# Sparse-attention units of two mixers: first outputs copied by ScalarE, rotated window keys one unit later, compressed values summed in PSUM

**Profile.** One profiled execution on the slowest core, in us unless ns is written; L12 is line 12 of the kernel. 1 busy time (PEld: TensorE's weight loads), 2 busy tenths in 40 slices (PEclk: granted clock), 3 DMA queues, 4 the chain that ended last, 5 costly groups with the idle time before them and its releaser, 6 DMA issues.

```text
span 2406.2 us, 34272 instructions
## 1 busy us (share of the span) xinstructions
PE 2341.2 (97%) x12320; PEld 1923.4 (80%) x12320; DVE 1415.5 (59%) x2367; ACT 1096.5 (46%) x1753; POOL 194.5 (8%) x165
## 2 busy tenths in 40 slices
PE   8999999999999999999999999999999999999998
PEld 6677888887888888888777888888867788888886
DVE  7867777436776677732648764334365777533434
ACT  5654444326886444432546553223154664422322
POOL 0520000000001000000310010000024001000002
PEclk9999999999999999999999999999999999999999
DMA  5113322232212232222220222222222112232222
GB/s 183 62 62 96 96 97 97 99 97 74 70 61 79 96 96 96 96 97 96 91 70 29 71 80 95 97 96 96 96 92 71 45 45 96 76 99 96 96 96 79
DMA packets 57412, 208.35 MB, mean 87 GB/s; under 512 B 6478, under 2 KB 6880, under 8 KB 56928
## 3 DMA queue, kind: packets, MB, share of 16 engines
q1 hardware_dynamic: 56736, 204.44, 25.8%
q0 software_dynamic: 576, 2.52, 0.3%
HBM read 204.84 MB, written 2.10 MB: 86 GB/s over the span
## 4 chain that ended last, share of the span: by engine, by line
PE 88%; DVE 6%; ACT 3%; DVEq 1%; issue 1%; POOL 0%; DMA 0%; SPq 0%; ACTq 0%; POOLq 0%
PE PS L1344 15%; PE PS L1346 15%; PE PS L1345 15%; PE PS L1381 9%; PE PS L1383 9%; PE PS L1382 9%; PE PS L1578 2%; PE PS L1566 1%; DVE WL L2055 1%; PE PS L1709 1%; PE PS L1476 1%; PE PS L1714 1%; PE PS L1455 1%; PE PS L1710 1%; PE PS L1452 1%
## 5 line engine op out<-in xcount | busy, mean ns | idle before, releaser
L1344 PE MATMUL PS<-HH,WH 128*128 128x512 f32 x1744 | 685.7, 393 | 4.9 <-DVE WL L2055 4.9
L2055 DVE TENSOR_TENSOR WL<-RAW,WH 128x1024 fp32r<-128x1024 f32 x357 | 452.4, 1267 | 389.2 <-ACT WH L710 387.8
L1346 PE MATMUL PS<-HH,WL 128*128 128x512 f32 x1744 | 679.5, 390 | 0.0
L1345 PE MATMUL PS<-HL,WH 128*128 128x512 f32 x1744 | 679.5, 390 | 0.0
L710 ACT ACTIVATE WH<-RAW 128x1024 fp32r<-128x1024 f32 x357 | 377.8, 1058 | 644.0 <-PE PS L1383 398.2
L1344 PEld LDWEIGHTS PS<-HH,WH 128*128 128x128 f32 x1744 | 327.8, 188 | 78.6 <-DVE WL L2055 6.7
L1346 PEld LDWEIGHTS PS<-HH,WL 128*128 128x128 f32 x1744 | 327.6, 188 | 69.1
L1345 PEld LDWEIGHTS PS<-HL,WH 128*128 128x128 f32 x1744 | 328.0, 188 | 67.2 <-issue 1.2
L1381 PE MATMUL PS<-MH,WH 128*128 128x512 f32 x864 | 337.1, 390 | 0.0
L1383 PE MATMUL PS<-MH,WL 128*128 128x512 f32 x864 | 336.2, 389 | 0.0
L1382 PE MATMUL PS<-ML,WH 128*128 128x512 f32 x864 | 336.1, 389 | 0.0
(11 more groups left out here) (372 smaller groups left out, 2876.4 us busy)
## 6 DMA issues: line engine op xcount, KB each, us to landing
RAW<-wstream SPq DMA_DIRECT2D x376, 512.0 KB, 3.3
X<-xt SPq DMA_DIRECT2D x4, 512.0 KB, 7.1
W<-cmp_w POOLq DMA_DIRECT2D x2, 1024.0 KB, 5.1
out<-X SPq DMA_DIRECT2D x8, 256.0 KB, 2.0
TAB<-tables SPq DMA_DIRECT2D x1, 1807.5 KB, 8.8
WS<-spatial_w SPq DMA_DIRECT2D x1, 512.0 KB, 8.2
BS<-spatial_b SPq DMA_DIRECT2D x1, 256.0 KB, 8.8
PW<-pool_w POOLq DMA_DIRECT2D x2, 128.0 KB, 2.3
```

The source lines that it names most:

```text
L1344: pe.matmul(PS[:, bank, :], WH[:, b, w], HH[:, k, :], start=(k == 0), stop=False)
L1345: pe.matmul(PS[:, bank, :], WH[:, b, w], HL[:, k, :], start=False, stop=False)
L1346: last = pe.matmul(PS[:, bank, :], WL[:, b, w], HH[:, k, :], start=False, stop=(k == DC - 1))
L2055: dve.tensor_tensor(WL[:, b, :], RAW[:, b, :], WH[:, b, :].bitcast(F32), ALU.subtract).then_inc(w_lo, slots)
```

**Old kernel.**

| what | value |
|---|---|
| median of three runs | 2404.58 us |
| profiled execution: its time | 2407.89 us |
| profiled execution: its span | 2406.2 us |
| TensorE matmul busy (PE) | 2341.2 us, 97% |
| VectorE busy (DVE) | 1415.5 us, 59% |
| ScalarE busy (ACT) | 1096.5 us, 46% |
| L2113, X<-X,PS 128x512 on VectorE, mean of one | 685 ns |
| first mixer, 1255 to 1303 us: PE, DVE, ACT busy | 42.9, 40.5, 33.2 of 48 us |
| the same, 1303 to 1330 us: PE, DVE, ACT busy | 27.0, 21.5, 17.1 of 27 us |

**Task.**

```python
for l in range(2):
    mixed = concat([nsa_mixer(...), gla_mixer(...), pool_mixer(...)])
    h = layer_norm(ALPHA * h + mixed @ w_out[l], ln1_g[l], ln1_b[l])
    ff = square(relu(h @ w_up[l])) @ w_down[l]
    h = layer_norm(ALPHA * h + ff, ln2_g[l], ln2_b[l])

# nsa_mixer: 6 query heads, 2 key/value heads
o = gate0 * softmax(q @ kc.T) @ vc      # 31 compressed blocks
  + gate1 * softmax(q @ ks.T) @ vs      # "selected" blocks, causal
  + gate2 * softmax(q @ kw.T) @ vw      # window, causal
# gla_mixer: o = o * rsqrt(mean(o * o) + eps), gated
```

**Patch.** ScalarE copies the outputs of units 0 to 2 from PSUM (`unit_first`) where VectorE did. The compressed products are no longer added by VectorE from a bank of their own: they open the accumulation in bank 1 that units 3 to 5 then add to, each one unit later than before. The rotary step of the window keys (`turn(5)`) moves behind `unit(2)` on VectorE, and on ScalarE the high parts of these keys (`high_keys(1)`), which wait for that step, move behind `take(18)`, in front of `unit_keep(2)`. The last gated-linear values and their squares move into the middle of tile 15. In the layer norm at the end of each layer three subtractions of the mean read it from PSUM instead of SBUF.

```diff
-        PTC = ZT[:, Z_PU[0], 0:2 * P].rearrange("p (e t) -> p e t", e=2)
+        PTC = [ZT[:, Z_PU[0], h * 2 * P:(h + 1) * 2 * P].rearrange("p (e t) -> p e t", e=2) for h in range(2)]
...
+        def mean_bank(n):
+
+            return z_bank(16) if n == 2 else 4
...
+                def unit_first(jj):
+                    act.wait_ge(at_o, UNIT0[l] + jj + 1)
+                    act.activation(ZT[:, NSA_OUT[jj], :], PS[:, unit_bank(jj), :], ACT.Copy).then_inc(u_own, 1)
...
-                take(15)
                 gla_root(1)
                 gla_out(2)
+                take(15)
...
                 hi(17)
+                unit_first(0)
                 high_queries(2)
                 cmp_exp(0)
                 unit(1)
                 take(17)
                 unit_keep(1)
                 hi(18)
+                unit_first(1)
                 cmp_keep(0)
-                high_keys(1)
                 unit(2)
                 cmp_exp(1)
                 take(18)
+                high_keys(1)
                 unit_keep(2)
                 keep_values(1)
                 hi(19)
+                unit_first(2)
...
                 for k in range(DC):
+                    if between and k == between[0]:
+                        between[1]()
...
                 def cmp_values(jj):
                     pe.wait_ge(c_ptc, NSA_PAIRS * l + jj + 1)
-                    pe.wait_ge(at_ptc, 4 * (UNIT0[l] + NSA_PAIRS + jj - (jj < 2)) + 1)
+                    if jj:
+                        pe.wait_ge(u_acc, NSA_PAIRS * l + jj)
+                    else:
+                        pe.wait_ge(v_kept, 2 * l + 2)
                     for i in range(TT):
                         for e in range(2):
-                            last = pe.matmul(PS[e * HD:(e + 1) * HD, 3, i * P:(i + 1) * P], VCS[:, i, e * HD:(e + 1) * HD],
-                                             PTC[:, e, :], start=True, stop=True)
-                    last.then_inc(c_v, 1)
+                            pe.matmul(PS[e * HD:(e + 1) * HD, unit_bank(NSA_PAIRS + jj), i * P:(i + 1) * P], VCS[:, i, e * HD:(e + 1) * HD],
+                                             PTC[jj % 2][:, e, :], start=(i == 0), stop=False)
...
-                    scores(short, full, ({2: (u_acc, UNITS * l + k)} if k <= NSA_PAIRS else {}) | frees)
+                    scores(short, full, ({2: (u_own, NSA_PAIRS * l + k)} if 0 < k <= NSA_PAIRS else {}) | frees)
...
                 def unit_values(k):
-                    if k > NSA_PAIRS:
-                        pe.wait_ge(u_acc, UNITS * l + k)
-                    values(UNIT0[l] + k, VTS[:, k // NSA_PAIRS, :, :], PT2, unit_bank(k))
+                    values(UNIT0[l] + k, VTS[:, k // NSA_PAIRS, :, :], PT2, unit_bank(k), k < NSA_PAIRS)
...
-                tile(15)
-                gla_squares(1)
-                gla_values(2)
+                def last_values():
+                    gla_squares(1)
+                    gla_values(2)
+
+                tile(15, (5, last_values))
                 gla_squares(2)
-                unit_scores(0, {3: (v_kept, 2 * l + 1), 4: (g_sd, 3 * l + 3),
+                unit_scores(0, {3: (v_kept, 2 * l + 1), 4: (g_sd, 3 * l + 2),
                                 5: (g_am, 3 * l + 3), 7: (g_ok, 3 * l + 3)})
+                pe.wait_ge(g_sd, 3 * l + 3)
                 tile(16)
...
                 unit_turn(2)
                 turn_values(1)
-                cmp_values(0)
                 unit_values(2)
                 cmp_turn(1)
                 cmp_scores(2)
-                unit_scores(3, {3: (c_acc, 3 * l + 1), 4: (c_sm, 6 * l + 5), 6: (c_ptc, 3 * l + 2)})
+                unit_scores(3, {4: (c_sm, 6 * l + 5), 6: (c_ptc, 3 * l + 2)})
                 tile(19)
                 unit_turn(3)
-                cmp_values(1)
-                pe.wait_ge(v_kept, 2 * l + 2)
+                cmp_values(0)
                 unit_values(3)
-                unit_scores(4, {3: (c_acc, 3 * l + 2)})
+                unit_scores(4, {})
                 tile(20)
                 unit_turn(4)
+                cmp_values(1)
                 unit_values(4)
...
-                frees = {0: (z_kept, Z_TILES * (l + 1)), 1: (u_acc, UNITS * (l + 1)), 3: (c_acc, 3 * l + 3)}
+                frees = {0: (z_kept, Z_TILES * (l + 1)), 1: (u_acc, NSA_PAIRS * (l + 1))}
...
+            def centre_late(n):
+                dve.scalar_tensor_tensor(X[:, n, :], PS[:, 6, :], -1.0 / D, X[:, n, :], ALU.mult, ALU.add)
...
-                    dve.tensor_tensor(X[:, n, :], X[:, n, :], MU[:], ALU.subtract)
+                    centre_late(n)
...
-                        dve.tensor_tensor(X[:, n + 2, :], X[:, n + 2, :], MU[:], ALU.subtract)
+                        centre_late(n + 2)
...
-                def cmp_add(jj):
-                    dve.wait_ge(c_v, NSA_PAIRS * l + jj + 1)
-                    o = ZT[:, NSA_OUT[jj], :]
-                    dve.tensor_tensor(o, o, PS[:, 3, :], ALU.add).then_inc(c_acc, 1)
-                    dve.drain()
...
                 def unit_add(k):
-                    b, jj = divmod(k, NSA_PAIRS)
+                    jj = k - NSA_PAIRS
+                    dve.wait_ge(u_own, NSA_PAIRS * l + jj + 1)
                     dve.wait_ge(at_o, UNIT0[l] + k + 1)
                     o = ZT[:, NSA_OUT[jj], :]
-                    if b == 0:
-                        ins = dve.tensor_copy(o, PS[:, unit_bank(k), :])
-                    else:
-                        ins = dve.tensor_tensor(o, o, PS[:, unit_bank(k), :], ALU.add)
-                    ins.then_inc(u_acc, 1)
+                    dve.tensor_tensor(o, o, PS[:, unit_bank(k), :], ALU.add).then_inc(u_acc, 1)
                     dve.drain()
...
                 turn(4)
-                unit_add(0)
                 cmp_soft(0)
                 unit(1, 17)
                 low_queries(2)
                 cmp_divide(0)
-                turn(5)
-                unit_add(1)
                 cmp_soft(1)
                 unit(2, 18)
+                turn(5)
                 low_keys(1)
                 cmp_divide(1)
-                cmp_add(0)
-                unit_add(2)
                 cmp_soft(2)
                 unit(3, 19)
                 cmp_divide(2)
-                cmp_add(1)
                 unit_add(3)
                 unit(4, 20)
                 unit_add(4)
                 unit(5, 22)
                 mix_low(0)
-                cmp_add(2)
                 unit_add(5)
```

More of the change, by code:

```diff
@@ L539, in program @@
         c_ptc = sem("c_ptc")
-        c_v = sem("c_v")
-        c_acc = sem("c_acc")
+        u_own = sem("u_own")
         u_acc = sem("u_acc")
@@ L1159, in cmp_keep @@
                     act.wait_ge(c_t, NSA_PAIRS * l + jj + 1)
-                    act.activation(PTC, PS[:, turned_bank(jj), 0:2 * P].rearrange("p (e t) -> p e t", e=2), ACT.Copy)\
+                    act.activation(PTC[jj % 2], PS[:, turned_bank(jj), 0:2 * P].rearrange("p (e t) -> p e t", e=2), ACT.Copy)\
                        .then_inc(c_ptc, 1)
@@ L1189, in gla_root @@
                     act.wait_ge(g_ki, l + 1)
-                    act.activation(SD[n], PS[:, 4, :], ACT.Sqrt, bias=tab("eps")[:, 0:1]).then_inc(g_sd, 1)
+                    act.activation(SD[n], PS[:, mean_bank(n), :], ACT.Sqrt, bias=tab("eps")[:, 0:1]).then_inc(g_sd, 1)
                 def keep(s):
@@ L1198, in mix_high @@
                     if kind == "nsa":
-                        act.wait_ge(u_acc, UNITS * l + NSA_PAIRS + n + 1)
-                        act.wait_ge(c_acc, NSA_PAIRS * l + n + 1)
+                        act.wait_ge(u_acc, NSA_PAIRS * l + n + 1)
                     elif kind == "pool":
@@ L1335, in _, with project @@
         def _(pe):
-            def project(i, c, bank=None, slots=1):
+            def project(i, c, bank=None, slots=1, between=None):
                 b = c % 2
@@ L1569, in turn_p, with values @@
                         last.then_inc(at_pt, 1)
-            def values(u, vt, PT=PT, bank=2):
+            def values(u, vt, PT=PT, bank=2, first=True):
                 for part, rows in enumerate(((2, 3), (0, 1))):
@@ L1578, in values @@
                             last = pe.matmul(PS[e * HD:(e + 1) * HD, bank, cols], vt[:, k, e * HD:(e + 1) * HD],
-                                             PT[:, e, at:at + cols.stop - cols.start], start=(part == 0 and k == 0),
+                                             PT[:, e, at:at + cols.stop - cols.start], start=(first and part == 0 and k == 0),
                                              stop=(part == 1 and k == 1))
@@ L1763, in mix_layer, with tile @@
                 z0 = L_IN[l]
-                def tile(s):
+                def tile(s, between=None):
                     if s >= 2:
                         pe.wait_ge(z_kept, Z_TILES * l + z_slot(s) - (s < Z_OG))
-                    project(0, z0 + z_slot(s), z_bank(s), 2 if s == Z_TILES - 1 else 1)
+                    project(0, z0 + z_slot(s), z_bank(s), 2 if s == Z_TILES - 1 else 1, between)
```

(2 more changed lines are left out.)

**After the run.** The kernel needs nearly the same time, 0.2% more.

| | kernel before | changed kernel |
|---|---|---|
| median of 20 runs | 2404.28 us | 2408.17 us |
| lowest to highest | 2400.3 to 2406.31 us | 2406.39 to 2412.24 us |
| profiled execution: its time, its span | 2407.89, 2406.2 us | 2407.69, 2406.0 us |
| PE, DVE, ACT busy | 2341.2, 1415.5, 1096.5 us | 2338.1, 1404.5, 1099.5 us |

The ratio is 1.002, with a 95% interval of 1.0013 to 1.0027: the change makes the kernel slower, by 3.9 us by the medians and by 3.1 to 6.5 us by the interval. The two profiled executions do not show this difference as a whole, because the one of before was slower than all its 20 timed runs. So they are compared by stretches, each from one landmark to the next: the product of the second gated-linear pair (L1924, L1935 after), the first reciprocal behind the attention (L2704, L2711 after), and the product that opens the norm at a layer's end (L1744, L1755 after).

The account below looks back on a forecast made before the run. The prediction took VectorE's list to pace the mixer up to about 1303 us and gapless TensorE behind that. Mixers at 0 to +1 us each and norms saving 2 us gave -2 to +1 us: 2402 us, 8 in 10 between 2393 and 2410.

Parts of the forecast that it names:

- The gain ahead of unit 2: In each mixer, TensorE's waits of 3.0 and 1.2 us leave the path; tile 18 starts about 6 us earlier.
- The stall: Before the values of unit 2, TensorE idles 5 to 6 us, as ScalarE's key copies wait for the rotary step.
- The lower clock behind the stall: Behind the idle time at unit 2's values, TensorE loses another 1 to 1.5 us to the clock.
- The sum: Tile 19 starts 0 to +1 us later a mixer; with the norms' saving, -2 to +1 us in all.
- gains left over likelier than losses: Sign of the whole sum, -2 to +1 us: a gain likelier, since the stall may be shorter than estimated.
- The norms: In the two layer norms, three subtractions on the path save about 1.2 us a norm, 2 us in all.

**Why the prediction was wrong: the stall was found, its price was too low.**

**The main cause.** The forecast was 2402 us, 2.6 us faster than before; the kernel became 3.9 us slower. The change is slower because one of its parts costs more than all the others gain. The rotary step of the window keys was moved behind unit 2 on VectorE and the key copies that need it in front of unit 2's copies on ScalarE. With these two places put back and all else kept as changed, the kernel took 2396.4 us instead of 2408.2, which is 7.1 us less than the kernel before timed beside it, where the changed kernel took 3.9 us more. With the move alone in the kernel before, the time rose from 2403.5 to 2413.1 us. So the move costs 9.5 to 11 us and the rest of the change gains about 7.

**The gain ahead of unit 2: right in kind, less sure in size.** Tile 18 was forecast to start about 6 us earlier. Counted from a product at the start of the attention, unit 2's turned blocks (the transposes that follow that tile) started 5.7 us earlier than in the profiled execution of before. TensorE's waits of 3.0 and 1.2 us did go away, and so did the stretches at the lower clock ahead of unit 2. But in the kernel before with only the norms' subtractions changed, whose attention code is the same, these blocks started earlier too in its one trace, and against that trace the gain is 2.9 and 4.4 us in the two mixers. That the 6 us came out so closely is in part luck. The gain was also bought in part by the postponed step: with the move undone, the blocks started 4.2 and 1.4 us later than in the changed kernel. All of it was handed back in the next 10 us.

**The stall: right in place and chain, a little small.** The prediction put 5 to 6 us of idle time in front of unit 2's values, behind key copies that wait for the rotary step. It measured 6.44 us in the first mixer and 6.26 in the second. The 6.44 us are 2.2 us until the rotary step is done, 2.5 us of key copies, and 1.7 us of unit 2's own first copies, which the prediction did not name.

**The lower clock behind the stall: the term that was mis-sized.** This is the step that failed. The prediction gave it 1 to 1.5 us, after the 2.64 against 1.49 us that eight matmuls took in the kernel before behind a shorter wait. Behind 6.44 us of idle time the whole product with the values ran at the lower level: 4.54 us against 2.16, 2.4 us lost, and 0.25 more on the turned compressed block behind it (0.62 against 0.37 us). In the second mixer another 0.3 us went on the compressed scores, 2.9 us in all. The granted clock in 1303 to 1318 us was 0.77, against 1.00 before; 4.54 against 2.16 is nearly the ratio of the two levels, 1.2 and 2.4 GHz. Stall and clock together cost 9.1 and 9.2 us a mixer, where the forecast was 6 to 7.5. The Trainium skill, "TensorE: Matmul & The Clock Gate", section "What's actually happening", says that the throttled level is the default and activity lifts it; this trace agrees: the granted clock fell while TensorE stood idle (1.00 in 1307 to 1308 us, 0.50 in 1309 to 1310) and was back at 1.00 from 1315 us, behind the values, and it stayed at 1.00 in 1303 to 1330 us where the move was undone and the wait was gone.

**The sum.** The forecast was that tile 19 starts 0 to 1 us later; it starts 2.4 us later. From the profile: 6.44 us of idle time, 2.38 and 0.25 us of lower clock, less 1.02 us of compressed products that moved to the next unit, make 8.05 us against 5.7 won. With two mixers that is +5 us, where 0 to +1 us a mixer allowed for +2 at most, and the norms' gain does not cover it. The mechanism was thus told in the right order, and "gains left over likelier than losses" was the wrong conclusion: nothing in the rows supported a shorter stall, and what was left out (the clock over the whole product, unit 2's own copies) had the same sign. The forecast of 2402 us itself lies 2.6 us under the kernel before, below what its own sum of -2 to +1 us reaches.

**The norms: right.** Two microseconds were forecast for the subtractions that read the mean from PSUM; alone in the kernel before they gave 1.9 us by the medians (ratio 0.9989, interval 0.998 to 0.9998), and some 3 us by the traces. One took 0.67 us after, against 0.92 to 1.2 before, while GpSimd subtracts the same mean from other rows. The Trainium skill, "SBUF — State Buffer", section "SBUF: two separate sides", says that a VectorE instruction with two SBUF inputs and a GpSimd instruction that reads SBUF exclude each other at a shared port; the trace agrees as far as durations go, since the form with one PSUM input ran at the speed of an undisturbed add (0.69 us).

**Which half of the move?** Both. With the rotary step alone back in its old place the stall fell from 6.4 to 2.1 us and the time to 2402.5 us. With unit 2's copies put ahead of the key copies instead, it fell to 2403.9 us, and TensorE waited 4.4 us for VectorE's division one step later. Only with both back did the wait in front of unit 2's values vanish and the time fall to 2396.4 us. The lower clock behind that wait was already gone with the step alone put back.

What stays open: in untouched code the two profiled executions differ by up to 2 us, and the old attention code differs by up to 2.7 us between two traces (108.7 us in the kernel before, 105.9 us with only the norms' subtractions changed). So the 2.3 us that the stretches add up to and the 3.9 us of the medians agree only within that, and how much of the loss is an undersized price and how much an oversized gain is not settled to the microsecond. The medians, with 1.9 to 3 us for the norms, put the loss of a mixer at about 3 us.

**What to carry to other kernels.**

To move work out of one wait, look at what stands behind its new place in every engine's list: an instruction that waits holds all behind it, so a producer postponed on one engine should not leave its consumer, on another engine, ahead of something the bottleneck needs sooner. Price a new stall of TensorE as idle time plus the lower clock on all that follows, in this kernel 6.4 + 2.6 us in the first mixer and 6.3 + 2.9 in the second, and take the second from the whole next product, not from the part that a shorter stall slowed. When a change bundles several moves, time the doubtful one alone: here one part cost 9.5 to 11 us and hid 7 us of gain. And before two traces are compared stretch by stretch, look how far the same code differs between two of them.

**What the runs showed of the hardware.**

Behind the long waits of TensorE in this stretch the lower clock came every time; behind short ones it came or did not, and their length did not tell which. Six waits of 4.2 to 6.4 us (the changed kernel, unit 2's copies put ahead of the key copies, the move alone; two mixers each) all ended at the lower level. In the changed kernel the 24 matmuls behind the wait took 4.54 us in both mixers, against 2.16 us in the next unit, but the 16 small ones that follow took 1.09 us in the first mixer and 1.38 in the second.

A wait of 2.1 us in the same place (rotary step put back) left those 24 matmuls at a mean of 348 ns in both mixers, near the 346 ns of all the units' values with the move undone: this wait cost no clock. Yet with the move undone a wait of 1.40 us ahead of unit 2's scores was followed by the lower level in the first mixer (2.71 us for eight matmuls), and one of 1.39 us in the second was not (1.54 us). So a price for the clock behind a short wait, taken from one execution, is one draw of several.
